# Paired output stores, an earlier last statistic, and another order of second-layer weight loads in a two-layer hybrid backbone

## The edit

The last program part of the second layer and the stores:

- A store moves two chunks of 128 features instead of one, when the second of them is scaled: 12 stores in place of 24, each twice as large.
- TensorE adds up the first half's squares behind the second tile of quarter 2, not behind the fourth; ScalarE makes two squares of that quarter ahead of the first half's 1/rms, not three.
- VectorE scales the first half's chunks from the fifth residual of quarter 2 on, not from the seventh; two chunks of quarter 2 are scaled behind the fifth and sixth residual of quarter 3, not behind the seventh and eighth.

The start of the second layer: `w_ukv`, the cached latents that go with it, and `w_uq` are issued behind the second and third pieces of `w_in`, not ahead of them.

```diff
@@ TensorE
                     for q in (2, 3):
                         for oc in range(8):
                             last_wout(q, oc)
-                            if oc == 3:
-                                last_stat(0) if q == 2 else last_stat(2)
+                            if oc == (1 if q == 2 else 3):
+                                last_stat(0 if q == 2 else 2)
                     last_stat(3)
@@ ScalarE
-                    for c in range(3):
+                    for c in range(2):
                         last_square(c, 2)
                     rstd(("st", DEPTH, 0), 0, D, rs[0], ("x", DEPTH), ("Ofull", l, 14))
-                    for c in range(3, 8):
+                    for c in range(2, 8):
                         last_square(c, 2)
@@ VectorE
                     for oc in range(8):
                         last_residual(2, oc)
-                        if oc > 5:
-                            final(oc - 6, 0)
+                        if oc > 3:
+                            final(oc - 4, 0)
                     for oc in range(8):
                         last_residual(3, oc)
-                        if oc < 6:
-                            final(oc + 2, 0)
-                        else:
-                            final(oc - 6, 2)
+                        if oc < 4:
+                            final(oc + 4, 0)
+                        elif oc < 6:
+                            final(oc - 4, 2)
                     for c in range(2, 8):
                         final(c, 2)
@@ GpSimd
                 else:
                     load_win(l, 1, ("wo", l - 1, 3, 1))
                     load_win(l, 2, ("wo", l - 1, 7, 1))
+                    load_kv(l)
+                    load_q(l)
                     load_piece(9)
...
                     load_win(l + 1, 0, ("ramp", l))
-                    load_kv(l + 1)
-                    load_q(l + 1)
@@ SyncE
             for q in (0, 2, 3):
                 cols = hsl(0) if q == 0 else slice(q * 256, (q + 1) * 256)
-                for c in range(8):
-                    for s, v in at("sp", ("y", c, q)):
+                for c in range(0, 8, 2):
+                    for s, v in at("sp", ("y", c + 1, q)):
                         e.wait_ge(s, v)
-                    e.dma_start(out=dr["yT"][c * 128:(c + 1) * 128, cols], in_=xT[:, c, cols]).then_inc(
-                        sig("yout", "y stored", by=16), 16)
+                    e.dma_start(out=dr["yT"][c * 128:(c + 2) * 128, cols].rearrange("(a p) t -> p a t", a=2),
+                                in_=xT[:, c:c + 2, cols]).then_inc(sig("yout", "y stored", by=16), 16)
```

## What the kernel has to compute

```python
def mixer_layer(x, mod, g_norm, w_in, g_q, w_uq, g_kv, w_ukv, pool_w, pool_s, conv_w, w_out, ctx=None, rope=None):
    shift, scale, gate = jnp.split(mod, 3, axis=-1)
    h = rmsnorm(x, g_norm) * (1.0 + scale[:, None]) + shift[:, None]
    u = h @ w_in                                     # 1024 -> 2816
    cq, ckv_raw, kr, g_mla, px, g_pool, cb, cc, ch, g_conv = jnp.split(u, offs, axis=-1)
    q = (rmsnorm(cq, g_q) @ w_uq)                    # queries, 4 heads
    ckv = rmsnorm(ckv_raw, g_kv)
    ...
    kv = (ckv_all @ w_ukv)                           # keys and values, 4 heads, 1536 keys
    attn = mla_attention(q_nope, q_rope, k_nope, kr_all, v)
    pool = pool_mix(px, pool_w, pool_s)
    conv = cb * short_conv(cc * ch, conv_w)
    mixed = jnp.concatenate([silu(g_mla) * attn, silu(g_pool) * pool, silu(g_conv) * conv], axis=-1)
    y = x + gate[:, None] * (mixed @ w_out)
    return y, ckv, kr
# after both layers: y = rmsnorm(x, g_final)
```

## Where the time went without the edit

| | |
|---|---|
| time, median of 3 runs | 486.22 us (485.52 to 487.28) |
| the profiled execution's own time | 484.19 us |
| its span on the slowest core (core 4) | 482.6 us |
| spans of all cores | 478.1 to 482.6 us |
| busy: TensorE / VectorE / ScalarE / GpSimd | 92% / 65% / 53% / 21% |
| granted TensorE clock of core 4, mean | 0.982 of full speed |
| DMA in four slices of 12 us from 241 us | 155, 170, 113, 88 GB/s |
| DMA in the last two slices | 131, 219 GB/s |

### Its profile

The page is one execution under the profiler, slowest core; times in us unless marked ns, Lnnn a source line. Parts: engine busy times, 40 slices in busy tenths (PEclk is TensorE's granted clock), DMA queues, the critical chain, the costliest instruction groups (busy, mean ns, idle before and its releaser), DMA issues.

```text
span 482.6 us, 9280 instructions; the slowest of 8 cores (478.1 to 482.6 us)
## 1 busy us (share of the span) xinstructions
PE 445.2 (92%) x3004; PEld 238.7 (49%) x3004; DVE 315.7 (65%) x515; ACT 254.0 (53%) x393; POOL 101.0 (21%) x198
## 2 busy tenths in 40 slices
PE   1779979999999899999999899999998999999991
PEld 0224545545443456565554345644443566665680
DVE  2359118857575988897436718657575999895476
ACT  3500067431427877886337966131337888885351
POOL 0630020611517122223400000000424122221000
PEclk9989979999999999999999999999999999999996
DMA  6999999997459999999799544234059999998036
GB/s 166 246 171 171 168 182 174 160 191 121 68 88 133 184 193 197 179 188 191 99 155 170 113 88 87 50 103 89 0 91 150 172 185 182 187 179 149 1 131 219
DMA packets 118943, 69.66 MB, mean 144 GB/s; under 512 B 104412, under 2 KB 107100, under 8 KB 117232
## 3 DMA queue, kind: packets, MB, share of 16 engines
q0 software_dynamic: 11760, 32.29, 42.3%
q1 hardware_dynamic: 107136, 36.77, 38.4%
HBM read 69.35 MB, written 6.82 MB: 158 GB/s over the span
## 4 chain that ended last, share of the span: by engine, by line
PE 67%; DMA 16%; DVE 4%; SPq 4%; issue 3%; ACT 2%; POOL 2%; DVEq 0%; ACTq 0%; POOLq 0%
PE psS L470 17%; DMA ring<-w_in 12%; PE psO L614 7%; PE psS L627 7%; PE psS L588 6%; PE psS L593 6%; PE psO L470 5%; PE psS L547 3%; SPq L1522 3%; DMA work<-work 2%; DMA xT_s<-xT 2%; PE psS L500 2%; PE psS L539 2%; PE psS L326 1%; DVE xT_s L1209 1%
## 5 line engine op out<-in xcount | busy, mean ns | idle before, releaser
L1165 DVE TENSOR_SCALAR_CACHE_REDUCE work<-psS 128x1536 f32<-128x1536 f32 x64 | 111.9, 1755 | 18.7 <-PE psS L593 8.4
L470 PE MATMUL psS<-hT,ring 128*128 128x512 bf16 x432 | 102.2, 385 | 1.6 <-DMA ring<-w_in 1.6
L833 ACT ACTIVATE work<-work,lowest 128x1536 bf16<-128x1536 f32 x52 | 81.4, 1568 | 5.4 <-DVE work L1165 5.0
L588 PE MATMUL psS<-knT,qnT 128*128 128x512 bf16 x192 | 72.8, 379 | 4.0 <-ACT hT L823 1.9
L593 PE MATMUL psS<-krall,qrT 68*128 68x512 bf16 x192 | 73.0, 380 | 0.0
L470 PEld LDWEIGHTS psS<-hT,ring 128*128 128x128 bf16 x432 | 41.6, 99 | 51.5 <-issue 5.5
L614 PE MATMUL psO<-work,hT 128*128 128x256 bf16 x384 | 47.1, 273 | 1.4 <-DMA work<-work 1.2
L614 PEld LDWEIGHTS psO<-work,hT 128*128 128x128 bf16 x384 | 37.0, 97 | 14.3 <-issue 4.4
L627 PE MATMUL psS<-mixT,ring 128*128 128x512 bf16 x176 | 39.6, 380 | 0.1
L1408 POOL TENSOR_TENSOR work<-work,mixT 128x256 f32<-128x256 f32 x32 | 21.5, 671 | 78.7 <-ACT work L840 78.7
L790 ACT ACTIVATE mixT<-psS,bias 128x512 bf16<-128x512 f32 x13 | 8.5, 689 | 49.0 <-DVE bias L928 39.4
(11 more groups left out here) (204 smaller groups left out, 696.1 us busy)
## 6 DMA issues: line engine op xcount, KB each, us to landing
ring<-w_in POOLq DMA_DIRECT2D x9, 1024.0 KB, 16.5
xT_s<-xT SPq DMA_DIRECT2D x8, 512.0 KB, 10.3
ring<-w_out POOLq DMA_DIRECT2D x4, 1024.0 KB, 9.8
work<-w_mod POOLq DMA_DIRECT2D x13, 256.0 KB, 10.3
mslot<-w_mod POOLq DMA_DIRECT2D x13, 256.0 KB, 14.3
ring<-w_in POOLq DMA_DIRECT2D x4, 512.0 KB, 11.0
ckvT_out<-work SPq DMA_DIRECT2D x4, 512.0 KB, 5.1
ring<-w_mod POOLq DMA_DIRECT2D x8, 256.0 KB, 11.6
```

Of the source, the lines that this page charges most:

```text
L470: ins = e.matmul(psG[b], slot[:, k * w + off:k * w + off + 128], hT[:, k, hsl(half)], start=(k == 0), stop=(k == 7))
L588: e.matmul(psG[b], qnT[h][:, t * 128:(t + 1) * 128], knT[h][:, c * 512:(c + 1) * 512], start=True, stop=False)
L833: e.activation(out=prob[u % 5], in_=ssb[u % 2], func=AF.Exp, scale=-1.0, bias=lowest[:, u % 4:u % 4 + 1], accum_out=sums[:, u % 4:u % 4 + ...
L1165: e.tensor_scalar(out=ssb[u % 2], in0=psS[u % 2][:, :], scalar1=1.0, scalar2=None, op0=ALU.mult, op1=ALU.min, accum_out=lowest[:, u % 4:u ...
```

## Forecast, written ahead of the run

It took a DMA to end the wait in two places: TensorE's `w_in` load at the second layer's start and SyncE's stores behind VectorE at the end. 1.6 + 1.6 + 0.3, discounted to 3.3 us, gave 483.0 us, range 480.9 to 485.4 us.

## On the chip

The edit saved 0.58% of the run time.

The changed kernel takes 483.48 us (median; 482.64 to 483.99) beside 486.22 us (483.97 to 487.38) for the kernel before: a ratio of 0.9942, 95% interval 0.992 to 0.9965, or 1.7 to 3.9 us less. The profiled execution took 483.48 us, with a span of 481.9 us on its slowest core, core 5, and 477.2 us on the fastest.

The account below looks back on a forecast made before the run.

Parts of the forecast that it names:

- the load order: Second layer's start: the second `w_in` piece lands several us earlier, so TensorE's 1.6 us wait goes and nearly all reaches the end.
- the stores: Kernel's end: with half the stores SyncE keeps up with VectorE; about 2.1 us go, less perhaps 0.5 us, counted as 1.6 us.
- the earlier statistic: Kernel's end: VectorE begins scaling about 1.5 us sooner, but is nearly always busy from 462 us on; counted as 0.3 us.
- what follows is TensorE work: Second layer's start: the reason given why nearly all of the 1.6 us saved on the `w_in` wait should reach the end.
- The forecast's way to a slower kernel: Second layer: w_ukv and latents end at 296.5 us, 5.3 us after their first reader; with costlier paired stores, about 489.9 us; slower 0.06.
- The last store, twice as large: Kernel's end: the larger last store was to take back perhaps 0.5 us of the about 2.1 us gained by fewer stores.

## Review

### Why the prediction was right in its time and wrong in its parts

The forecast was 483.0 us (480.9 to 485.4 us), 3.3 us less than before; 483.48 us were measured, 2.74 us less. The direction and the range held. The sum behind it had three terms, 1.6 us for the load order, 1.6 us for the stores and 0.3 us for the earlier statistic; the traces show 0, up to 0.95 and 0.88 us. That the total came so close is partly luck: two terms were too large, one was too small, and of the 2.74 us only 1.8 us are found in the traces. **The main cause of the gain is the end of the kernel, not the order of the loads: there VectorE finishes 0.88 us sooner, and the last store follows it more closely, so that the last part, from the first quarter tile to the end, fell from 28.2 to 26.4 us (medians of the cores).** With the paired stores and the earlier statistic alone, the time was 0.9936 of that of the kernel before (0.9916 to 0.9956); with the load order as well it was 0.9946 (0.9925 to 0.9967) on the same chip.

**The load order: a wait that was covered.** The profile before showed one wait of TensorE in the second layer's first tiles, 1.6 us for a weight load, and the forecast let all of it reach the end, since "what follows is TensorE work". That step failed. The load did come sooner (it landed 8.5 us behind its issue, not 16.5 us), and the wait went. But two tiles on, TensorE needs the second half's normalised input, which VectorE and ScalarE make chunk by chunk at their own pace. A TensorE that isn't held by the load gets there sooner and waits for four chunks (0.20 us, then three times 0.33 us); one that was held finds them ready. The stretch around it, from the first layer's output projection to the second layer's pooling input, took 76.9 us on all cores, before and after. It could have been read before the change: in the same execution five cores didn't wait for that load at all, had the four short waits, and took as long as the three that did.

With the granted clock at 1.00, a wait of 1.62 us cost nothing, one of 2.05 us cost 0.39 us and one of 2.17 us cost 0.50 us: 1.66 us are free. At a lower clock the cover is thin: where the granted clock averaged 0.96 over the stretch, TensorE came to the input later and waited 0.24 us for it in place of 1.2 us, and of a 1.56 us wait for the load some 1.1 us were paid (79.15 us beside 78.06 us on a core of the same execution that didn't wait). So the new order can save the part of a wait above the cover, and most of the wait where the clock falls; in the two executions compared at first the clock was 1.00 there on every core. By itself it gave 0.9987 of the time (0.9971 to 1.0002), and the mean over cores and executions of the span, the mean span, fell by 0.5 us (standard error 0.24); beside the two edits of the end it gave nothing that could be measured.

**The late readers were no danger.** The forecast's way to a slower kernel was that `w_ukv`, now behind two ring loads, would come too late. It landed 13.6 us behind its issue at 260.62 us, at 274.2 us, and its first reader came some 18 us later.

**The stores: the issue was read rightly, the landing was too cheap.** With single stores SyncE issues one every 0.49 us while VectorE scales a chunk in 0.40 us, so it falls behind: it was 2.8 us behind VectorE on the slowest core (a median of 2.4 us) and is now 0.46 us behind it, where the forecast had 0.7 us. The last store, twice as large, was to cost 0.5 us more; it takes 0.95 us more from issue to end (1.8 to 2.7 us), so some 0.95 us are left of 1.9. With the stores paired and nothing else, it took 3.45 us, and the time was 1.000 of that before (0.9984 to 1.0016): VectorE ends as late as before, and the engines are full through the whole burst. The first half's last stores may still be in their way: in one execution without them it was 2.9 us. The Trainium skill says under "Perfetto Trace Analysis", What "DMA-bound" means, that a kernel can be bound by the issuing engine's sequencer rather than by the DMA engines. The trace agrees: with single stores SyncE ended 2.4 us behind VectorE, and on core 4 the busy share of the DMA engines, in slices of 0.275 us, swung between 6 and 9 tenths in the burst; with pairs it stood at 9 tenths.

**The statistic: a small idle time was overlooked.** The forecast counted 0.3 us, since "from 462 us on" VectorE was nearly always busy. Most of the gain lies ahead of 462.4 us. These are VectorE's rows in the kernel before, with the idle time ahead of each in brackets:

```profile
460.59 0.48 DVE L1198 SCALAR_TENSOR_TENSOR xT_s<-psO,modT,xT_s 128x256 f32<-128x256 f32 x1 [2.12 <-PE psO L641]
461.46 0.48 DVE L1198 SCALAR_TENSOR_TENSOR xT_s<-psO,modT,xT_s 128x256 f32<-128x256 f32 x1 [0.39 <-PE psO L641]
462.33 0.48 DVE L1198 SCALAR_TENSOR_TENSOR xT_s<-psS,modT,xT_s 128x256 f32<-128x256 f32 x1 [0.39 <-PE psS L641]
462.74 0.74 DVE L1209 SCALAR_TENSOR_TENSOR xT_s<-xT_s,g_finalT_s,work 128x512 f32<-128x512 f32 x1
```

Behind the residual of 460.59 us it stands still twice for 0.39 us, waiting for TensorE. With the scaling begun two residuals sooner, it has a chunk to scale there; after the change, on core 5:

```profile
461.99 0.48 DVE L1198 SCALAR_TENSOR_TENSOR xT_s<-psO,modT,xT_s 128x256 f32<-128x256 f32 x1 [0.39 <-PE psO L641]
462.39 0.74 DVE L1209 SCALAR_TENSOR_TENSOR xT_s<-xT_s,g_finalT_s,work 128x512 f32<-128x512 f32 x1
463.05 0.48 DVE L1198 SCALAR_TENSOR_TENSOR xT_s<-psO,modT,xT_s 128x256 f32<-128x256 f32 x1
463.44 0.74 DVE L1209 SCALAR_TENSOR_TENSOR xT_s<-xT_s,g_finalT_s,work 128x512 f32<-128x512 f32 x1
```

From the first residual of the quarters to its last chunk VectorE is idle for 3.58 us, where it was idle for 4.36 us. That is 0.78 us of the 0.88 us by which its last chunk comes sooner (23.16 us behind the first quarter tile, not 24.04 us, on every core). From there on VectorE has work without a break to its end, so what is filled ahead is gained in full. With this edit alone the mean span fell by 1.0 us (standard error 0.2) on one chip and by 0.9 us (0.25) on another, though the time of the slowest core showed only 0.1% (0.9989 of that before, 0.9971 to 1.0007).

**What stays open.** The profiles place 1.8 us of the 2.74 us. The interval of the time (1.7 to 3.9 us) holds 1.8 us, and the mean span fell by 1.75 to 2.0 us on the chip where it was compared; the rest may be no more than the scatter of the slowest core: the cores of one execution reached the last part at times 3.5 us apart. On a third chip the two edits of the end gave 0.9979 (0.9951 to 1.0006) in the time and 1.6 us in the mean span. Whether pairs and statistic are worth more together than apart (1.6 to 2.0 us beside 0.4 us and 0.9 to 1.0 us) was not settled. On that chip one of the two slowest cores of the traced execution waited 1.42 us for the weight load at a clock of 0.96, and its stretch was 79.4 us beside 78.0 us on two cores at that clock that didn't wait; the whole change wasn't run there, so what the load order gives where the clock falls is open.

### What to carry to other kernels

Before a wait is put into a sum, look at what the waiting engine needs next: if a second producer runs at its own pace and is about to be waited for anyway, the first wait is free up to that slack, and cores of the same execution that didn't wait show it. The slack holds for the clock at which it was read: here it was 1.66 us at full clock and some 0.5 us where the clock had fallen. Where an engine works without a break to the end, every small hole ahead of that stretch is worth its full length; add up the holes instead of saying "nearly busy". Fewer and larger stores help an issue-bound end, but the last store then takes longer to land, so count both.

### What the runs showed of the hardware

- A full burst of stores ends with a tail. In the changed kernel, core 5's last 11 us (40 slices of 0.275 us):

```profile
DMA  1099998299710299899999999999999999200000
GB/s 60 37 365 372 372 357 328 86 320 346 190 41 15 74 335 343 291 343 335 320 354 324 320 328 309 324 328 331 328 380 302 332 357 317 78 26 26 11 0 0
```

  After some 5.5 us at 291 to 380 GB/s there is about a microsecond at 11 to 78 GB/s. A rate of 22 to 26 GB/s is about a sixteenth of the full one, as if one of the 16 engines were late. With single stores the trace of the kernel before ends without such a tail. The Trainium skill says under "DMA: Bandwidth & Descriptors", Latency and other measured facts, that engines 7 and 15 are usually slower than the others in traces, and ties this, as a best guess, to DMAs with software descriptors. The stores of this burst went out on the hardware queue, and no run here shows which engine was late, or why.

- In some executions TensorE's clock fell where the second layer begins, with no pause ahead of it. On core 1 of the kernel with the paired stores alone (us, busy us of PE, PEld, DVE, ACT and POOL with their instructions, granted clock, DMA share, GB/s):

```profile
250.00:259.10 9.10, 9.10 (x44) 4.08 (x42) 5.61 (x9) 7.28 (x12) 0.53 (x1) 1.00 1.06 166
259.10:267.30 8.20, 8.20 (x33) 3.42 (x32) 3.97 (x7) 4.06 (x7) 1.06 (x2) 0.84 1.01 174
```

  TensorE was busy for all of the 9.10 us ahead; then the granted clock was 0.84 on average, between its two levels, and 24 matmuls (L486) took 6.24 us where they took 5.34 us at 1.00. The clock fell on all cores of that execution and on none of the two that were compared at first, and the stretch from the first layer's output projection to the second layer's pooling input was longer by 0.9 us or more. Such a stretch is to be compared only where the clock is the same.
